# Expert blocks of 128 rows with their own weights as three products of high and low halves; the two 192-row experts in the middle of the order; tokens turned before the second up products

### What is the reference?

```python
# One layer, 1024 tokens of 1024 features; T = 1024, D = 1024, 32 experts of F = 512, top 2 of 8 in one of 4 groups
def reference(x, mem, ...):
    h = x
    hn = rms_norm(h, norm_mix_w)
    h = h + concatenate([conformer_conv(...), s5_mixer(...)]) @ w_out
    h = h + memory_cross_attention(rms_norm(h, norm_x_w), rms_norm(mem, norm_mem_w), ...)
    h = h + hierarchical_moe(rms_norm(h, norm_ffn_w), ...)
    return rms_norm(h, final_norm_w)

def hierarchical_moe(h, wg, bg, we, be, w1, w3, w2):
    ...
    def expert_block(args):              # a block of tokens of one expert
        xblk, e = args
        hid = jax.nn.silu(xblk @ w1[e]) * (xblk @ w3[e])
        return hid @ w2[e]
    ...                                  # each token: its two experts' rows, weighted by its gates
```

### What does the change do?

The 14 expert blocks of 128 rows whose weights serve one block only are computed with three fp32r products in place of each float32 one. ScalarE writes the high half of each weight piece into one of four slots of its own (`whi`), and VectorE writes the low half over the piece in its ring slot; both run up to three steps ahead of the products, in each engine's own order. Tokens and hidden rows are parted in the same way, through a further tile (`xprod`). The ring of weight pieces has 14 slots in place of 18. The two experts with a further block stay in float32, and come after five and ten of the 64-row blocks. Each block's tokens are turned ahead of the second up products of the block before. The expert order is computed before the row slots, and `gate_act` and `hid` share a tile.

```diff
         add(place, place, 128)
-    while long or short:
-        if short:
-            add(short[0], short[0], 64)
-            short.pop(0)
-        if long:
-            add(long[0], long[0], 128)
-            if long[0] < n_fixed + n_wide:
-                add(long[0], n_experts + long[0] - n_fixed, 64, len(plan) - 1)
-            long.pop(0)
+    wide, long = long[:n_wide], long[n_wide:]
+    turns = len(short) // (n_wide + 1)
+    for n, place in enumerate(short):
+        add(place, place, 64)
+        if n % turns == turns - 1 and wide:
+            at = wide.pop(0)
+            add(at, at, 128)
+            add(at, n_experts + at - n_fixed, 64, len(plan) - 1)
+        elif long:
+            at = long.pop(0)
+            add(at, at, 128)
     return plan
...
     assert at[0] <= 176
-    by_place = sb("by_place", 176, [P, NE, NE])
-    ovcmp = sb("ovcmp", 180, [P, MAXOV, NE])
+    by_place = sb("by_place", 92, [P, NE, NE])
+    ovcmp = sb("ovcmp", 198.5, [P, MAXOV, NE])
     at[0] = 192
...
     HALF = KD // 2
-    RAW_AT = (128, 136, 144, 152, 96, 104, 112, 120, 0, 8, 16, 24, 32, 40, 160, 168, 176, 184)
-    NRAW = len(RAW_AT)
+    RAW_AT = (128, 136, 144, 152, 96, 104, 112, 120, 0, 8, 16, 24, 176, 184)
+    HIGH_AT = (32, 40, 160, 168)
+    NRAW, NHIGH = len(RAW_AT), len(HIGH_AT)
     raw = [sb(f"raw{i}", at_kb, [P, HALF, F]) for i, at_kb in enumerate(RAW_AT)]
+    raw_lo = [sb(f"raw_lo{i}", at_kb, [P, HALF, F], F32R) for i, at_kb in enumerate(RAW_AT)]
+    whi = [sb(f"whi{i}", at_kb, [P, HALF, F], F32R) for i, at_kb in enumerate(HIGH_AT)]
     xg = [sb(f"xg{i}", 80 + 4 * i, [P, D]) for i in range(2)]
+    xprod = [sb(f"xprod{i}", 80 + 4 * i, [P, KD, P]) for i in range(2)]
+    xw_lo = [sb(f"xw_lo{i}", 80 + 4 * i, [P, KD, P], F32R) for i in range(2)]
     xw = sb("xw", 88, [P, KD, P])
-    gate_act = sb("gate_act", 92, [P, F])
-    hid = sb("hid", 94, [P, F])
+    xw_hi = sb("xw_hi", 88, [P, KD, P], F32R)
+    hid = sb("hid", 92, [P, F])
+    hidT_lo = sb("hidT_lo", 94, [P, KF, P], F32R)
     hidT = sb("hidT", 196.5, [P, KF, P])
+    hidT_hi = sb("hidT_hi", 196.5, [P, KF, P], F32R)
     yb = [sb(f"yb{i}", 198.5 + 4 * i, [P, D]) for i in range(2)]
...
         return (up_a_done if first else up_b_done), user + 1
+
+    split = [rows == P and sum(b[3] == w for b in plan) == 1 for _, _, rows, w in plan]
+    steps = []
+    for i in range(NP_):
+        steps += [(i, "up_a"), (i, "up_b")] + ([(i - 1, "down")] if i > 0 else [])
+    steps.append((NP_ - 1, "down"))
+    step_parts = {"up_a": UP_L[0:2], "up_b": UP_L[2:4], "down": DOWN}
+    split_steps = [n for n, (i, _) in enumerate(steps) if split[i]]
+    high_no = {(steps[n][0], part): 2 * g + j for g, n in enumerate(split_steps)
+               for j, part in enumerate(step_parts[steps[n][1]])}
+    parted_behind = {step: [] for step in steps}
+    for g, n in enumerate(split_steps):
+        at_step = max(n - 3, split_steps[g - NHIGH // 2] if g >= NHIGH // 2 else -1)
+        if at_step >= 0:
+            parted_behind[steps[at_step]].append(n)
+    WHI0 = 4 + 4 * KD
+    split_no = {i: n for n, i in enumerate(i for i in range(NP_) if split[i])}
 
...
 
+            def parts_in(i, part):
+                n = high_no[i, part]
+                pe.wait_ge(table_lo_ready, WHI0 + n + 1)
+                return whi[n % NHIGH], raw_lo[piece_no[i, part] % NRAW]
+
             def turn_tokens(i):
...
                 for half in range(2):
-                    if rows == P:
+                    if split[i]:
+                        hi, lo = parts_in(i, UP_L[2 * part + half])
+                        for c in range(HALF):
+                            k = half * HALF + c
+                            last = split_product(bank[2 + part][:], xw_hi[:, k, :], xw_lo[i % 2][:, k, :],
+                                                 hi[:, c, :], lo[:, c, :], k == 0, k == KD - 1)
+                    elif rows == P:
                         w = piece_in(i, UP_L[2 * part + half])
...
                 rows = plan[i][2]
-                pe.wait_ge(hidT_ready, i + 1)
+                if split[i]:
+                    pe.wait_ge(pT_lo_ready, 2 * NT + split_no[i] + 1)
+                else:
+                    pe.wait_ge(hidT_ready, i + 1)
                 wait_for(pe, yb_ready, i)
+
+                def by_feature(w):
+                    return w[:].rearrange("p c n -> p (c n)").rearrange("p (f d) -> p f d", d=D)
                 for part in range(2):
-                    w = piece_in(i, DOWN[part])[:].rearrange("p c n -> p (c n)").rearrange("p (f d) -> p f d", d=D)
+                    if split[i]:
+                        hi, lo = (by_feature(w) for w in parts_in(i, DOWN[part]))
+                        for f in range(KF // 2):
+                            g = part * (KF // 2) + f
+                            for half in range(2):
+                                cols = slice(half * BANK, (half + 1) * BANK)
+                                last = split_product(bank[5 + half][:], hidT_hi[:, g, :], hidT_lo[:, g, :],
+                                                     hi[:, f, cols], lo[:, f, cols], g == 0, g == KF - 1)
+                        continue
+                    w = by_feature(piece_in(i, DOWN[part]))
                     for f in range(KF // 2):
...
                     turn_hidden(i - 1)
-                up(i, 1)
                 if i + 1 < NP_:
                     turn_tokens(i + 1)
+                up(i, 1)
                 if i > 0:
                     down(i - 1)
             turn_hidden(NP_ - 1)
             down(NP_ - 1)
 
+            pe.wait_ge(slots_ready, 4)
             further = pe.value_load(meta[0:1, MAXOV:MAXOV + 1], min_val=0, max_val=MAXOV)
...
                 if n < NRAW:
+                    if RAW_AT[n] == 176:
+                        sp.wait_ge(slots_ready, 3)
                     if RAW_AT[n] == 128:
                         full(sp, ("s", NT - 1, 1))
                     if RAW_AT[n] == 96:
                         for half in range(2):
                             full(sp, ("h2", NT - 1, half))
-                    if RAW_AT[n] == 40:
-                        full(sp, ("h2T", NT - 2, 1))
-                        sp.wait_ge(xn_out[0], 16 * NT // 2)
                 else:
                     sp.wait_ge(*freed_by(n - NRAW))
                 place = plan[i][0]
                 if place not in expert:
                     if place >= NFIX:
-                        sp.wait_ge(slots_ready, 3)
+                        sp.wait_ge(slots_ready, 1)
                         expert[place] = sp.value_load(order[0:1, place:place + 1], min_val=0, max_val=NE - 1)
                     else:
                         expert[place] = place
                 load_piece(n % NRAW, part, expert[place], raw_in[n % NRAW // 2])
+            sp.wait_ge(slots_ready, 4)
             further = sp.value_load(meta[0:1, MAXOV:MAXOV + 1], min_val=0, max_val=MAXOV)
...
                 _, n, rows, _ = plan[i]
+                if i >= 2 and split[i - 2]:
+                    pool.wait_ge(up_b_done, i - 1)
                 wait_for(pool, xg_turned, i - 1)
...
                 pool.wait_ge(xn_out[b], 16 * NT // 2)
-            pool.wait_ge(slots_ready, 2)
+            pool.wait_ge(slots_ready, 3)
             gather(0)
...
             scatter(NP_ - 1)
+            pool.wait_ge(slots_ready, 4)
             further = pool.value_load(meta[0:1, MAXOV:MAXOV + 1], min_val=0, max_val=MAXOV)
             for b in range(2):
                 pool.wait_ge(y_sent[b], 16 * ((NP_ + 1 - b) // 2))
                 pool.wait_ge(xg_in[b], 16 * ((NP_ + 1 - b) // 2))
 
             def further_block(o):
-                pool.wait_ge(slots_ready, o + 4)
+                pool.wait_ge(slots_ready, o + 5)
                 pool.sem_inc(rows_moved, 1)
...
                 act.wait_ge((up_a_done if rows == P else up_b_done), i + 1)
-                wait_for(act, hid_ready, i)
+                wait_for(act, hid_turned, i)
                 src = bank[2][:] if rows == P else bank[7][HP:P, :]
-                nc.scalar.activation(gate_act[0:rows, :], src, ACT.Silu).then_inc(gate_ready, 1)
+                nc.scalar.activation(hid[0:rows, :], src, ACT.Silu).then_inc(gate_ready, 1)
 
             def hidden_out(i):
                 rows = plan[i][2]
                 act.wait_ge(hid_turned, i + 1)
-                nc.scalar.activation(hidT[:, :, 0:rows], bank[4][:, 0:KF * rows].rearrange("p (f n) -> p f n", n=rows),
+                to = hidT_hi if split[i] else hidT
+                nc.scalar.activation(to[:, :, 0:rows], bank[4][:, 0:KF * rows].rearrange("p (f n) -> p f n", n=rows),
                                      ACT.Copy).then_inc(hidT_ready, 1)
...
 
+            def tokens_high(i):
+                act.wait_ge(xprod_ready, split_no[i] + 1)
+                wait_for(act, up_b_done, i)
+                nc.scalar.activation(xw_hi[:], xprod[i % 2][:], ACT.Copy).then_inc(hT_hi_ready, 1)
+
```

(95 more changed lines are left out.)

### What did one profiled run look like?

One profiled execution on the slowest core, in us unless ns is written; L12 is line 12 of the kernel. 1 busy time (PEld: TensorE's weight loads), 2 busy tenths in 40 slices (PEclk: granted clock), 3 DMA queues, 4 the chain that ended last, 5 costly groups with the idle time before them and its releaser, 6 DMA issues.

```text
span 1484.7 us, 13762 instructions
## 1 busy us (share of the span) xinstructions
PE 1312.1 (88%) x5153; PEld 778.4 (52%) x5153; DVE 531.8 (36%) x781; ACT 335.1 (23%) x574; POOL 350.2 (24%) x494
## 2 busy tenths in 40 slices
PE   4999986898899998999993699999999999999920
PEld 4444455677678856888872344444444444444400
DVE  5699999526633232323226410001000001000035
ACT  3200020323522442343421001111111111111123
POOL 5077869985000000000000001111111111111014
PEclk7999997978999999999995699999999999999965
DMA  9000400332240310000035577789999999999453
GB/s 295 36 1 0 163 35 1 100 100 86 89 157 1 114 71 0 15 29 15 29 128 240 205 281 285 287 336 413 411 409 402 392 393 388 393 390 394 161 210 150
DMA packets 67075, 282.29 MB, mean 190 GB/s; under 512 B 12192, under 2 KB 20464, under 8 KB 41408
## 3 DMA queue, kind: packets, MB, share of 16 engines
q1 hardware_dynamic: 55104, 259.82, 45.4%
q0 software_dynamic: 8384, 17.21, 3.4%
q10 hardware_dynamic: 3520, 4.36, 0.8%
HBM read 265.11 MB, written 25.69 MB: 196 GB/s over the span
## 4 chain that ended last, share of the span: by engine, by line
PE 84%; DVE 6%; issue 3%; ACT 2%; DMA 2%; SPq 1%; POOL 1%; POOLq 0%; ACTq 0%; DVEq 0%
PE bank L855 15%; PE bank L876 12%; PE bank L862 9%; PE bank L484 6%; PE bank L663 6%; PE bank L665 6%; PE bank L664 6%; PE bank L528 6%; PE bank L614 4%; PE bank L538 4%; DVE h L1589 2%; PE bank L707 2%; PE bank L743 2%; PE bank L598 1%; PE bank L558 1%
## 5 line engine op out<-in xcount | busy, mean ns | idle before, releaser
L855 PE MATMUL bank<-raw,xw 128*128 128x512 f32 x512 | 229.6, 602 | 2.8 <-DVE xw L1592 2.8
L1592 DVE TENSOR_TENSOR hid<-gate_act,bank 64x512 f32<-64x512 f32 (+1 forms) x34 | 23.2, 683 | 522.3 <-PE bank L855 306.5
L876 PE MATMUL bank<-raw,hidT 128*64 128x512 f32 (+1 forms) x544 | 178.6, 596 | 1.1 <-ACT hidT L1533 1.1
L1589 DVE SCALAR_TENSOR_TENSOR yT<-conv_in,taps,yT 128x1024 f32<-128x1024 f32 x120 | 165.7, 1381 | 4.4
L855 PEld LDWEIGHTS bank<-raw,xw 128*128 128x128 f32 x512 | 96.8, 192 | 121.2 <-issue 116.9
L1210 POOL DMA_INDIRECT y_rows<-yb,rows_of_block x34 | 32.8, 964 | 499.2 <-ACT yb L1542 499.2
L862 PE MATMUL bank<-raw,xw 128*64 128x512 f32 x576 | 130.8, 596 | 0.0
L528 PE MATMUL bank<-xT,slab 128*128 128x512 f32 x256 | 112.8, 603 | 1.8 <-ACTq L1304 1.8
L876 PEld LDWEIGHTS bank<-raw,hidT 128*64 128x64 f32 (+1 forms) x544 | 66.5, 162 | 87.7 <-issue 85.0
L1182 POOL MEMSET upper<- 128x128 f32 x1 | 0.2, 205 | 394.5 <-PE bank L665 394.5
L1541 ACT ACTIVATE yb<-bank 64x512 f32<-64x512 f32 (+1 forms) x34 | 20.2, 594 | 298.0 <-PE bank L876 298.0
(11 more groups left out here) (306 smaller groups left out, 2021.9 us busy)
## 6 DMA issues: line engine op xcount, KB each, us to landing
raw<-moe_w SPq DMA_DIRECT2D x192, 1024.0 KB, 13.1
h<-x SPq DMA_DIRECT2D x16, 512.0 KB, 7.6
ytile<-y_rows SPq DMA_DIRECT2D x8, 1024.0 KB, 7.3
slab<-w_in SPq DMA_DIRECT2D x3, 2048.0 KB, 13.9
slab<-xk_w SPq DMA_DIRECT2D x2, 2048.0 KB, 10.2
slab<-xv_w SPq DMA_DIRECT2D x2, 2048.0 KB, 9.6
slab<-w_out SPq DMA_DIRECT2D x2, 2048.0 KB, 9.1
w_rows<-xq_w SPq DMA_DIRECT2D x8, 512.0 KB, 3.5
```

The source lines that it names most:

```text
L855: last = nc.tensor.matmul(bank[2 + part][:], xw[:, k, :], w[:, c, :], start=(k == 0), stop=(k == KD - 1))
L876: last = nc.tensor.matmul(out, hidT[:, g, 0:rows], w[:, f, half * BANK:(half + 1) * BANK], start=(g == 0), stop=(g == KF - 1))
L1589: return V.scalar_tensor_tensor(out=out, in0=a, scalar=s, in1=b, op0=op0, op1=op1)
L1592: return V.tensor_tensor(out, a, b, op)
```

### How long did it take before?

| | us |
|---|---|
| median of 3 runs (1483.39 to 1492.35) | 1485.36 |
| the profiled execution's own time | 1486.46 |
| its span in the trace | 1484.7 |
| PE busy (share of span) | 1312.1 (88%) |
| L855, up products of 128-row blocks, busy | 229.6 |
| L876, down products, busy | 178.6 |
| L862, up products of 64-row blocks, busy | 130.8 |
| DVE busy | 531.8 (36%) |
| ACT busy | 335.1 (23%) |
| moe_w to raw: 192 loads of 1 MB, median issue to landing | 13.1 |
| first block of tokens is in SBUF | 831.8 |
| last down product ends | 1417.2 |

### Did it help?

The edit saved 1.1% of the run time.

The changed kernel took 1471.4 us (median of 5 runs, 1466.33 to 1475.72) beside 1485.72 us for the kernel before: a ratio of 0.9894, 95% interval 0.9859 to 0.9928. It is faster by 14 us where 46 were forecast; the time lies above the range given.

A forecast was written before the change was run, and what follows sets the result against it. TensorE was taken to bound the expert stage, with weight supply becoming the second bound. 1485 - 63 (shorter products) + 3 (first block) + 17 (weight waits) - 3 (earlier turn) = 1439 us, range 1418 to 1463.

The forecast's parts named there:

- What bounds the kernel: Expert stage: TensorE bounds it, always busy at full clock; DMA engines near their limit at 394 to 414 GB/s.
- 63 us less on TensorE, from 0.88 us a product to 3 x 0.23: Up and down products of 14 blocks: 336 replaced, each 0.19 us shorter, 63 us less, all on the path setting the end.
- ScalarE's and VectorE's halves fit beside TensorE: Expert blocks: six pieces cost ScalarE 11.4 and VectorE 13.7 us; VectorE's 18 us a block just fits beside two fixed blocks.
- its way to end slower: Every block: helpers waiting for pieces not landed stall TensorE and loads, 5 us in each of 14, 1500 us; slower chance 0.03.
- 17 us of waits for weights: Expert stage: weights become the second bound, a pair demanding 450 GB/s where at most 414 was seen; waits put at 17 us.
- The bound by supply: Whole stage: 206 MB to move after 828 us, 500 or 523 us, ending at 1335 or 1360 at best.
- The earlier turn gives back 3 us: Turning tokens ahead of the second up products of the block before: gives back about 3 us.
- The first block waits 3 us more for its tokens' halves: Start of the expert stage: the first block waits some 3 us more for its tokens' halves.
- The wide experts, the two with a further block, give the ring time to refill in the middle: Middle of the stage: wide experts let the weight ring refill, but 14 slots and halves three steps ahead smooth little.
- the 20 put down: Expert stage: forecast waits of 17 us for weights and 3 us for the first block's token halves.

The follow-up runs named there:

- the last run: Changed kernel with half of each weight piece of the 18 float32 experts loaded, halves up to four steps ahead and own token tiles: 1444.34 us, ratio 0.9727.

### Why was the prediction wrong?

**The main cause.** With three fp32r products in place of each float32 one, TensorE's work in the expert stage became 50.6 us shorter (583.1 to 532.5), but the kernel became only 14 us faster. With that much less work a pair of a 64-row and a 128-row block ran into a closed chain over ScalarE and VectorE: the end of the 64-row block's down product, the copy of its result, the first high half behind it (1.9 us), four low halves of the weights (2.29 each) and one of the hidden rows, and the next tokens' product, high and low half (1.21, 1.07, 1.24), 16.15 us until TensorE may start the next up product. With TensorE's 16.55 us up to the end of the next 64-row down product it makes a period of 32.7 us, where the kernel before took 34.8 and TensorE's own work needs 30.5. With own tiles for the tokens' product and low half, which freed the gathers, the period stayed at 32.70 us where the clock stayed up.

Two further limits stand at nearly the same height. A gather may be issued only behind a second up product and lands 9 us later, 1.1 to 2.2 us too late. And a pair needs about 13.6 MB of weights and rows, 33 us at the 410 GB/s seen. With weight halves made up to four steps ahead and own tiles for the tokens, which open the chain and free the gathers, the kernel took 0.9857 of the time before and ScalarE waited 88.5 us for loads. With half of each weight piece of the 18 float32 experts left out, but the chain in place, it took 0.99. With both it took 0.9727 (1444.34 us), at a period of 30.5. No single one of these changes gave a gain over the changed kernel that can be measured; together they gave 1.7%. A part of that is the clock: where the chain alone held TensorE, it waited 1.91 us a pair in one piece, most of the up products behind it took 7.3 us in place of 5.7, and the pair 34.3 in place of 32.7. That cost 13 us in the kernel with the lighter loads alone, and little in the changed kernel, where late gathers split the wait.

**Point by point.**

- *What bounds the kernel.* That TensorE bounded the stage before, and the DMA engines stood right behind it, was right.
- *63 us less on TensorE, from 0.88 us a product to 3 x 0.23.* The right mechanism, a size too large: up and down products of 128-row blocks fell from 338.0 to 285.0 us, by 53. At full clock eight products took 6.87 to 7.06 us before and about 5.7 after, 0.87 against 0.71 each. The 0.88 was the longer of two durations seen, and 0.23 the spacing rounded down: 3 x 0.23 is 0.69. A difference of 0.16 in place of 0.19 over 336 products gives 54 us.
- *ScalarE's and VectorE's halves fit beside TensorE.* This is the step that failed, and with it the term for waits. Their sum does fit: VectorE was busy 47.6 of the 80 us from 920 to 1000, some 19 us in a period of 33. But it was checked as a sum, not as an order. ScalarE and VectorE take their work in the order written, so the halves for a 128-row block's down product stood behind the copy of the result of the block before, which waits for TensorE and has nothing to do with them, and the next block's up halves and tokens stood behind those. The prediction named a loop only as its way to end slower, at 5 us a block, and of another cause: pieces not landed, for which ScalarE waited 0.0 us here. The loop that was there waits for TensorE's own down product, and cost about 1.9 us a pair. In one such pair ScalarE had been idle for 9.26 us when the copy began, with the high half standing behind it. The Trainium skill, "TensorE: Matmul & The Clock Gate", section "Architectural detail: the array is 16× 32×32, not 1× 128×128", says that the queues of ScalarE and VectorE are strictly first in, first out; the trace agrees, with the 16.15 us chain above.
- *17 us of waits for weights.* No wait of TensorE in the changed kernel is put down to a weight. It waited 34.3 us in all behind its first turn: 17.4 for late gathers, 15.8 for the tokens' low half, 1.1 for hidden rows. The bound by supply was worked out for the stage as a whole, at 1335 to 1360 us, where its own terms (828 and 500 or 523 us) give 1328 to 1351; and it holds by stretch. The DMA engines ran at 410 GB/s between the wide experts, but at 315 from 860 to 920 us and at 351 around a wide one, and time in which they do not run full is not made up, so the supply bites at a pair and not in the total. The Trainium skill, "HBM Reference", section "Specifications (TRN2)", has a core that streams alone at about 425 GB/s; the highest slice here was 421, with gathers and scatters in between.
- *The earlier turn gives back 3 us.* In waits it gave nothing: with TensorE's order alone put back, these were 32.0 us in place of 34.3. But there the up products lost 11 us to the clock, and the stage took 576.6 us in place of 570.5; in the kernel's time (a ratio of 0.9931, 0.9904 to 0.9958) the turn's worth is not settled. The shared tile delays the issue of a gather to the end of the second up product two blocks before, and the earlier turn wants it sooner: about 8 us for a gather that takes 8.5 at the median. The latency stood in the trace before (9.3 us at the median from 860 us on). Yet this lateness was not what cost the time: with own tiles for the tokens' product and low half the late gathers went, and with the turn put back too, and the waits for the tokens' low half grew to 31.3 and 30.9 us. Two waits in one loop stand in for each other, so neither can be counted alone.
- *The first block waits 3 us more for its tokens' halves.* It waited 3.73 us where it waited 1.38 before, 2.4 more. The second waited as well, 4.21 after 1.38, 2.8 more, which the sum left out. And the stage began 4.1 us later, which was not forecast at all: the first gather took 8.3 us in place of 4.1, with two weight loads now in flight beside it. With them held back it took 4.3.
- *The wide experts, the two with a further block, give the ring time to refill in the middle.* Right in kind. With them first again the chain that ended last ran over three weight loads of 24.5 to 25.6 us, where it runs over none in the changed kernel's stage, and the stage took 576.6 us in place of 570.5. In the kernel's time, 1481.06 us, a ratio of 0.9943 (0.9914 to 0.9972) against 0.9894 (0.9859 to 0.9928), the gain is not settled.

Of the gap of 32 us between 1439 and 1471 about 30 are thus accounted for: 12 us of work saved too little (50.6 for 63), about 15 us of waits and late start beyond the 20 put down (34.6 more than before), and the 3 us forecast for the turn. With chain, gathers and supply all out of the way the kernel took 1444 us, near the forecast, but by luck: of other terms. TensorE's work was 57 us less there, not 63, and 15.3 us of waits were left behind the first turn, none of them put down to a weight.

### What carries over to other kernels?

When the busiest engine's work shrinks, write out the order of the helper engines over one period of the loop and follow it round: a sum of busy time that fits says nothing about a chain that closes. Compare supply and demand by stretch, not over the stage, and expect several limits within a few per cent of each other; then one remedy only moves the wait, and what they are worth shows only when all of them are lifted. Look at the engine's clock before comparing periods: a wait in one piece can cost more than its length. Work that a helper can do at once (here the halves for a down product) should not stand behind a copy that waits for the busy engine.

### What did the runs show of the hardware?

- With own tiles for the tokens' product and low half, one wait of 1.91 us on TensorE, at full clock before it, was in most pairs followed by products 0.43 us apart for some 3 us, a granted clock of 0.66 in a 5 us window (part at 1.2 GHz, part at 2.4), so that a first up product took 7.3 in place of 5.7 us. Where a late gather split the wait into 1.27 and 0.37 us the clock stayed at full. Not each wait of 1.91 us did it: behind the one that ended at 931.48 us the product took 5.67. Nor did each longer one: with halves up to four steps ahead, a wait of 3.14 us behind a wide expert's blocks was followed by products at full clock once and at half clock once.
- A gather of 128 rows took 4.1 us with no load in flight, 8.3 beside two loads of 1 MB, 8.5 at the median in the full stage and 6.8 with half of each weight piece of the float32 experts left out (338 GB/s from 920 to 1000 us). With these lighter loads and the faster pairs of the last run (398 and 316 GB/s in the two 40 us windows of that stretch) it was 8.4.
- Three fp32r products of 128x512 took 0.71 us and the float32 product that they replace 0.87, so they save 18% of it.
